# The sample tokens' attention unit goes from last to third from the end

### What is the reference?

```python
def sink_softmax(logits, sinks):
    s = jnp.broadcast_to(sinks.astype(jnp.float32).reshape(N_KV_HEADS, GROUP, 1, 1),
                         logits.shape[:-1] + (1,))
    p = jax.nn.softmax(jnp.concatenate([logits, s], axis=-1), axis=-1)
    return p[..., :-1]

def swa_sample(h, k_prev, v_prev, w_q, w_k, w_v, w_o, sinks, rel_table):
    ...
    kc = jnp.concatenate([k_prev.astype(k_new.dtype), k_new], axis=1)
    vc = jnp.concatenate([v_prev.astype(v_new.dtype), v_new], axis=1)
    ...
    logits = jnp.einsum('nqkgd,nskd->nkgqs', q, kc,
                        preferred_element_type=jnp.float32) * ATTN_SCALE + bias
    logits = jnp.where(valid, logits, NEG_INF)
    p = sink_softmax(logits, sinks)
    o = jnp.einsum('nkgqs,nskd->nqkgd', p.astype(vc.dtype), vc)
    y = o.reshape(N, T, D_MODEL) @ w_o
    ...
```

### Which lines change?

The sample unit is inserted as number 30 of 33, so two prompt units follow it. The tests for it become `!= SAMPLE` and `== SAMPLE`. Until unit 31 five projection groups of the last tile but one are held back instead of three; two of them go with unit 31 and three with unit 32. In these last two units "attn" stands after the first projection group instead of before it.

```diff
-SAMPLE = len(UNITS)
-TILE_FIRST = [next(n for n, (i, g) in enumerate(UNITS) if BLOCKS[i][0] == c0) for c0, c1 in A_o] + [SAMPLE]
-TILE_LAST = [TILE_FIRST[t + 1] - 1 for t in range(NTO - 1)] + [SAMPLE]
-TILE_OF = [max(t for t in range(NTO) if TILE_FIRST[t] <= n) for n in range(SAMPLE)]
+SAMPLE = 30
+UNITS.insert(SAMPLE, (17, 0))
+NU = len(UNITS)
+TILE_FIRST = [next(n for n, (i, g) in enumerate(UNITS) if BLOCKS[i][0] == c0) for c0, c1 in A_o] + [NU]
+TILE_LAST = [TILE_FIRST[t + 1] - 1 for t in range(NTO)]
+TILE_OF = [max(t for t in range(NTO) if TILE_FIRST[t] <= n) for n in range(NU)]
...
-    limit = len(BETWEEN) - 3
-    for n in range(SAMPLE + 1):
+    limit = len(BETWEEN) - 5
+    for n in range(NU):
         out.append(("values", n))
-        ahead = n + 2 if n + 2 <= SAMPLE else None
+        if n >= NU - 2:
+            limit = len(BETWEEN) - (3 if n < NU - 1 else 0)
+        ahead = n + 2 if n + 2 < NU else None
         if ahead:
             out += [("scores", ahead), ("exp", ahead, 0)]
-        if n < SAMPLE:
+        if ahead:
             out.append(("attn", n))
         fill()
+        if not ahead:
+            out.append(("attn", n))
         if ahead:
             out += [("bias", ahead, 0), ("exp", ahead, 1)]
         fill()
...
-    limit = len(BETWEEN)
     while n_fill < len(BETWEEN):
         fill()
-    out.append(("attn", SAMPLE))
     return out
...
-        held[4] = held[5] = (("attn", SAMPLE),)
+        held[4] = held[5] = (("attn", NU - 1),)
...
```

More of the change, by code:

```diff
@@ L611, in tensor_program @@
             if what == "scores":
-                if a[0] < SAMPLE:
+                if a[0] != SAMPLE:
                     scores(*a)
@@ L989, in vector_program @@
                 dve.wait_ge(*at("exp", n, kb))
-                if n < SAMPLE:
+                if n != SAMPLE:
                     g = UNITS[n][1]
```

### Where does the old version spend its time?

One profiled execution on the slowest core, in us unless ns is written; L12 is line 12 of the kernel. 1 busy time (PEld: TensorE's weight loads), 2 busy tenths in 40 slices (PEclk: granted clock), 3 DMA queues, 4 the chain that ended last, 5 costly groups with the idle time before them and its releaser, 6 DMA issues.

```text
span 1560.4 us, 23097 instructions; the slowest of 8 cores (1554.7 to 1560.4 us)
## 1 busy us (share of the span) xinstructions
PE 1464.9 (94%) x8190; PEld 757.9 (49%) x8190; DVE 684.1 (44%) x1214; ACT 404.1 (26%) x723; POOL 147.9 (9%) x277
## 2 busy tenths in 40 slices
PE   1879999989999999999998999978999999999996
PEld 0334554545555555555554544444555555555553
DVE  1775666652233223412268456764224222422257
ACT  2421111331100110011143477763110111011143
POOL 1000001010000000000001222221000000000000
PEclk9999999999999999999999999998999999999998
DMA  9543216532222213222203798975223222322224
GB/s 200 147 71 72 36 26 55 49 57 39 30 38 34 41 25 43 36 33 36 41 1 55 116 132 127 126 109 73 30 34 46 35 39 35 42 36 33 41 61 176
DMA packets 64000, 95.97 MB, mean 62 GB/s; under 512 B 17010, under 2 KB 33906, under 8 KB 63858
## 3 DMA queue, kind: packets, MB, share of 16 engines
q0 software_dynamic: 47744, 70.96, 33.2%
q1 hardware_dynamic: 16146, 23.54, 5.1%
HBM read 153.16 MB, written 14.30 MB: 107 GB/s over the span
## 4 chain that ended last, share of the span: by engine, by line
PE 88%; DVE 4%; issue 2%; DMA 2%; ACT 2%; SPq 1%; DVEq 0%; ACTq 0%; POOLq 0%
PE ps L432 42%; PE ps L412 23%; PE ps L397 11%; PE ps L506 6%; DVE H L796 1%; DMA X<-xT 1%; PE ps L568 1%; PE ps L374 1%; PE ps L533 1%; PE ps L573 1%; DMA WR<-wp 1%; SPq L1085 1%; PE ps L488 1%; DVE YST L796 1%; PE ps L479 0%
## 5 line engine op out<-in xcount | busy, mean ns | idle before, releaser
L432 PE MATMUL ps<-H,WR 128*128 128x448 bf16 (+1 forms) x3520 | 656.2, 348 | 8.2 <-DVE H L796 7.7
L432 PEld LDWEIGHTS ps<-H,WR 128*128 128x128 bf16 x3520 | 341.3, 97 | 321.9 <-issue 16.9
L412 PE MATMUL ps<-SB,WR 128*128 128x448 bf16 (+1 forms) x2080 | 389.0, 348 | 2.2 <-DMA WR<-wp 2.2
L841 DVE TENSOR_TENSOR SB<-SG,ps 128x448 bf16<-128x448 f32 (+1 forms) x220 | 133.8, 608 | 510.8 <-PE ps L432 508.9
L677 ACT ACTIVATE SG<-ps 128x448 f32<-128x448 f32 (+1 forms) x220 | 117.2, 533 | 722.9 <-PE ps L432 722.9
L412 PEld LDWEIGHTS ps<-SB,WR 128*128 128x128 bf16 x2080 | 201.2, 97 | 187.1 <-issue 4.6
L1074 POOL DMA_DIRECT2D WR<-wp x266 | 140.7, 530 | 1320.3 <-PE ps L432 616.0
L827 DVE TENSOR_TENSOR X<-X,ps 128x448 f32<-128x448 f32 (+1 forms) x280 | 167.2, 609 | 165.8 <-PE ps L412 165.4
L397 PE MATMUL ps<-H,WR 128*128 128x448 bf16 (+1 forms) x960 | 194.1, 361 | 13.9 <-DVE H L796 7.1
L397 PEld LDWEIGHTS ps<-H,WR 128*128 128x128 bf16 x960 | 94.0, 98 | 113.9 <-issue 30.4
L647 ACT ACTIVATE SQ<-X 128x448 bf16<-128x448 f32 (+2 forms) x160 | 84.1, 566 | 138.7 <-DVE X L827 101.2
(11 more groups left out here) (94 smaller groups left out, 509.5 us busy)
## 6 DMA issues: line engine op xcount, KB each, us to landing
WR<-wp POOLq DMA_DIRECT2D x234, 256.0 KB, 5.2
X<-xT SPq DMA_DIRECT2D x4, 1792.0 KB, 25.8
WR<-wp POOLq DMA_DIRECT2D x32, 224.0 KB, 4.3
yT<-YST SPq DMA_DIRECT2D x4, 1792.0 KB, 6.3
Bscr<-REP SPq DMA_DIRECT2D x2, 1536.0 KB, 6.6
X<-xT SPq DMA_DIRECT2D x8, 225.0 KB, 14.1
yT<-YST SPq DMA_DIRECT2D x4, 320.0 KB, 3.5
TB<-Bscr POOLq DMA_DIRECT2D x2, 512.0 KB, 16.3
```

Source lines behind the costliest of these rows:

```text
L412: mm = e.matmul(ps[:, b, 0:n], lhsT=w[:, k, :], rhs=src[:, k, c0:c1], start=k == 0, stop=k == npl - 1)
L432: mm = e.matmul(ps[:, b, 0:n], lhsT=w[:, k, :], rhs=H[:, k, c0:c1], start=k == 0, stop=k == NCH - 1)
L841: e.tensor_tensor(out=SB[:, jj, c0:c1], in0=SG[:, SG_NO[l, j, ti] % 3, 0:n], in1=ps[:, bank["up", l, j, ti], 0:n], op=ALU.mult).then_inc(* ...
```

### What were the times without the change?

| | |
|---|---|
| median of three runs | 1563.01 us |
| the profiled execution's own time | 1561.91 us |
| its span (slowest core; all cores 1554.7 to 1560.4) | 1560.4 us |
| granted TensorE clock, mean by core | 0.979 to 0.983 |
| TensorE matmul busy | 1464.9 us, 94% of the span |
| VectorE busy | 684.1 us, 44% |
| ScalarE busy | 404.1 us, 26% |
| chain of waits that ended last | 88% TensorE, 4% VectorE |

### Faster or slower?

Change in run time: -0.21%.

The changed kernel took 1558.75 us (median of 13 runs) against 1562.98 us for the kernel before in the same runs; the ratio is 0.9979, with a 95% interval of 0.9971 to 0.9987. That is about 3.3 us off (2.0 to 4.5). In some executions, of either kernel, the cores of one die run at a lower granted clock from end to end and the time is up to 1831 us; ratios and intervals in this document leave these out, medians do not. The profiled execution took 1557.89 us, its slowest core 1556.3 us.

What follows compares the result with a forecast made beforehand. The prediction took TensorE to be bound there by a relay with ScalarE and VectorE, not by matmuls. Waits 2.2 us shorter plus most of 1.67 us of slow matmuls saved some 3.5 us, giving 1559.5 us, between 1556.0 and 1563.5.

Steps and rivals of the forecast that it cites:

- the forecast worked out 3.5: End of the attention: 2.2 us less waiting plus most of 1.67 us of slow matmuls, together some 3.5 us saved.
- 2.8 us ahead of unit 31's values: Gap behind the moved sample: 0.60 + 0.63 + 1.73 us, less about half a microsecond of scores, plus handing over.
- 1.2 ahead of the last unit's: Gap after unit 31, two groups behind it and a 1.14 us norm pair ahead of its product: roughly 1.2 us.
- 0.6 ahead of the last tile: Gap after the last unit, three groups behind it and a norm pair ahead of its product: roughly 0.6 us.
- a held group for 1.1 us: Projection groups behind the last two units: about 1.1 us each, from 3.29 us for three.
- 6.80 us of waits before: Two gaps in the kernel before, 3.52 us for unit 31's product and 3.28 us for the sample's; 4.6 us forecast instead.
- most of 1.67 us would come back behind the last wait: Last projection tile: its first 32 matmuls take 1.67 us more than the next 32; most returns as the gap shortens.
- the two terms: End of the attention: waiting falls by 2.2 us, and most of 1.67 us of slow matmuls after the last gap returns.
- a relay over two banks: Values steps overwrite two banks the unit before still normalises from, so TensorE waits for ScalarE, then VectorE; gaps 3.52 and 3.28 us.
- The way to a slower kernel: Three gaps, each followed by 1.67 us of slow matmuls: 9.6 us against 8.5, ending near 1564.5 us; slower had chance 0.05.

### Why was the prediction right, and where its terms were off?

The forecast was 1559.5 us, between 1556.0 and 1563.5, most likely within 0.3%. Measured were 1558.75 us against 1562.98, a ratio of 0.9979 (0.9971 to 0.9987).

**The main cause** is in the last 35 us of the attention. From the values step of the fourth unit from the end to the first feed-forward matmul the slowest core took 34.58 us before and 31.04 after: 3.54 us less, where the forecast worked out 3.5. TensorE's waits for VectorE's normalising product fell from 7.12 to 5.41 us (1.71 less), since five projection groups instead of three were left to put between the last units. The matmuls took 1.83 us less. About 1.6 of that is one period of half clock fewer; the other 0.2 is no gain, for the sample's scores now run before this stretch.

**It is the held groups, and the sample's new place is not needed.** With five groups held, the later product kept and the sample unit left last, the kernel took 1556.48 us, ratio 0.997 (0.996 to 0.9981), and this stretch 29.74. With the sample moved and only three groups held, it took 1561.24 us, ratio 1.0003 (0.9985 to 1.0021), and the stretch 33.20. The full change's stretch stands between them. Given the held groups, moving the sample made the stretch 1.30 us longer on the slowest cores: its long product (1.73 us) then lies ahead of a unit with no group in front of it, a 3.11 us wait, and the clock falls to 0.50. That is a price of the clock: on the one core where it did not fall, the changed kernel's stretch took 29.37 us. Whole-kernel times do not show this cost, as the two ratios' intervals overlap.

**The waits were forecast too short.** The forecast had 2.8 us ahead of unit 31's values, 1.2 ahead of the last unit's and 0.6 ahead of the last tile, 4.6 in all; measured were 3.11, 1.66 and 0.64, 5.41 in all. The first was short by the handing over between engines: about 0.7 us in the rows, where the forecast's sum leaves some 0.3. The second counted the norm pair of 1.14 us ahead of the product, but not the add of 0.42 us ahead of that pair, which waits in its turn for the first held group. The forecast also took a held group for 1.1 us, from a row of three that ran partly at half clock; at full clock three take 2.86 us, 0.95 each. Against that, its 6.80 us of waits before left out a third wait of 0.32 us that went too. With the product put first on VectorE the second and third wait vanished, the stretch took 29.63 us and the kernel 1556.4 us; a 0.99 us wait for a bank was new. So the later product, a part of the change, was a cost.

**The clock gave more than forecast.** That most of 1.67 us would come back behind the last wait was right: the tile's first half went from 6.18 to 4.51 us. With 24 spare matmuls in that gap of the kernel before, and nothing else changed, it also took 4.51 us, and the kernel 1560.28 us against 1562.12 (ratio 0.9988, 0.9979 to 0.9997). The slow half clock was thus the price of idling. The forecast left out the same price behind the first long wait, which stands in both kernels: 3.24 us of half-clock loss in all before, measured against the kernel with held groups alone, whose clock stays full on its slowest core, and 1.59 after, measured against the core of the same execution whose clock stays full. The Trainium skill, TensorE: Matmul & The Clock Gate, section "What's actually happening", says that "the default state is throttled, and activity releases the throttle". The traces agree for most cores: 0.50 in the 2.3 us behind a 3.11 us wait, then back to 1.00 while TensorE works on; one core of the eight kept 1.00 behind the same wait.

So the two terms were off in opposite directions, waits saved 1.7 and not 2.2 us, faster matmuls 1.8 (of which 1.6 is the clock) and not 1.3, and the sum came out right partly by luck. The mechanism, a relay over two banks with a slow restart behind a long wait, was right; what the forecast did not separate is which part of the change gained.

**The way to a slower kernel** was three waits, each followed by slow matmuls, 9.6 us against 8.5. That sum counted slow matmuls behind only one of the two long waits before, and added to 1563.01 us it gives 1564.1, not 1564.5. It did not happen because the two later waits, 1.66 and 0.64 us, left the clock at 1.00.

### What carries over to other kernels?

Where two engines hand a bank back and forth, keep independent matmul groups for every handover at the end of a stage, and spread them so that no single wait is long: on the slowest core of one execution each, a stretch with waits of 2.18, 1.78 and 1.56 us (5.52 in all) was 1.3 us shorter than one with waits of 3.11, 1.66 and 0.64 us (5.41 in all). A wait on TensorE costs its own length and, as behind most waits of 3.1 to 3.5 us here, slow matmuls after it. Put the product that frees a bank ahead of work that nobody waits for yet: the other order cost 1.41 us of the stretch. Before moving a long unit, ask what will stand between its product and the next step that needs it.

### What did the runs show of the hardware that was not expected?

Whether a wait of about 3 us lowers the clock varies between cores of one execution. In the changed kernel seven cores show slow matmuls behind the 3.10 to 3.11 us wait, and core 3 none: its stretch took 29.37 us against 31.04 on core 7, by the same program. In the kernel before, core 2 kept the full clock behind a wait of 3.14 us (4.51 us for the tile's first half), and the other seven lost it behind 3.27 to 3.28 us (6.18 us). The window row of core 3 of the changed kernel behind its wait:

```profile
1037.60:1039.80 2.20, 2.17 (x19) 1.54 (x20) 1.10 (x2) 0.66 (x2) 0.00 (x0) 1.00 0.00 0
```

With the held groups alone, six cores kept the full clock behind a wait of about 2.2 us, and two did not. Core 1 took 31.14 us for the stretch and core 2 30.41, where the six took 29.72 to 29.83. The window row of core 1 behind that wait:

```profile
1037.40:1039.60 2.20, 2.20 (x10) 0.90 (x10) 1.32 (x2) 0.75 (x1) 0.00 (x0) 0.50 0.00 0
```

Why one core falls and another does not stays open. The time is that of the slowest core of eight, so a price that some cores pay can be in it but need not be: in this execution with the held groups alone the slowest core, 6, paid none, and core 1, which paid it, ended 0.1 us sooner.
